# Hybrid decoder layer on eight cores: a new order of the head, and a second layernorm shared out at the end

## The diff under test

In the head, rows of x_prev are loaded first: each of the first four weight loads waits for one more odd row block, and the parameters of the scan (`bcflat`) come after two more row blocks. The ada columns are computed as pairs (scale and shift of the same 512 columns), and rows are modulated a quarter of the channels at a time. Two row blocks of x_own are loaded and scaled before the u blocks. The 16 u blocks of x_prev and the 16 of x_own use one reading of w_u. At the end, for the first seven row blocks ScalarE subtracts the mean and divides by the deviation, DVE multiplies by the gain, and the bias has been written into the output ahead of time, to which GpSimd's queue adds the rows on storing; the last row block is finished as before.

```diff
 def fill_order():
 
-    o = [("ada", 0)]
+    tp = lambda own, j: [("tp", own, j, 0), ("tp", own, j, 1)]
+    o = tp(0, 0) + tp(0, 1) + tp(0, 2) + tp(0, 3) + [("ada", 0)]
+    o += tp(0, 4) + tp(0, 5) + tp(0, 6) + tp(0, 7) + [("ada", 1)]
+    o += [("mint", r, g8) for r in range(2) for g8 in range(4)]
+    o += [("ada", 2), ("ada", 3)] + [("lag", i) for i in range(16)]
+    o += [("ada", i) for i in range(4, 8)]
+
+    o += [("u", 0, 0, j) for j in range(8)]
     for j in range(8):
-        o += [("tp", 0, j, 0), ("tp", 0, j, 1)]
-        if j % 2 == 1:
-            o += [("ada", 1 + j // 2)]
-    o += [("lag", i) for i in range(16)] + [("mint", r, g8) for r in range(2) for g8 in range(4)]
-    o += [("ada", i) for i in range(5, 8)]
-
-    n = 0
-    for n2 in range(2):
-        for j in range(8):
-            o += [("u", 0, n2, j)]
-            if n % 2 == 1:
-                o += [("tp", 1, n // 2, 0), ("tp", 1, n // 2, 1)]
-            n += 1
+        o += [("u", 0, 1, j)]
+        if j in (0, 2, 4, 5):
+            o += tp(1, {0: 0, 2: 1, 4: 2, 5: 3}[j])
 
     n = 0
     for n2 in range(2):
         for j in range(8):
             o += [("u", 1, n2, j)]
-            b, r = n * 3 // 8, n * 3 % 8
-            if r < 3:
-                o += [("ug", 0, b)]
-            elif r < 6:
-                o += [("s", 0, b), ("r2", 0, b)]
+            if n < 4:
+                o += tp(1, 4 + n)
+            elif n >= 4:
+                b, r = (n - 4) // 2, (n - 4) % 2
+                if r == 0:
+                    o += [("ug", 0, b)]
+                else:
+                    o += [("s", 0, b), ("r2", 0, b)]
             n += 1
...
-        return [("ada", name[1] // 4, name[1] % 4, c) for c in range(2)]
+        return [("ada", 1 - name[1] % 2, name[1] // 2, c) for c in range(2)]
...
-        return [("u", name[1], name[2], c) for c in range(2)]
+        return [("u", name[2], c) for c in range(2)]
...
-                        if n2 == 0 and j % 4 == 0:
-                            e.wait_ge(mod_done, 32 * own + 16 * (j // 4) + kc + 1)
+                        if own and n2 == 0 and j % 4 == 0:
+                            e.wait_ge(mod_done, 32 + 16 * (j // 4) + kc + 1)
+                        elif n2 == 0 and j % 4 == 0:
+                            e.wait_ge(mod_done, 8 * (kc // 4) + 4 * (j // 4) + kc % 4 + 1)
                         ins = e.matmul(bk, lhsT=src[:, kc, j * 128:(j + 1) * 128], rhs=w[kc // 8][:, kc % 8, :], start=(kc == 0), stop=(kc == 15))
...
             fun(m8, den, AF.Exp)
+            write_row(0, 0)
             fun(sin1, f1_, AF.Sin, scale=SIN_SCALE)
             fun(cos1, tA, AF.Sin, scale=-SIN_SCALE, bias=HALF_PI)
             fun(tse, f1_, AF.Sin, scale=SIN_SCALE)
             fun(tce, tA, AF.Sin, scale=-SIN_SCALE, bias=HALF_PI)
+            write_row(0, 1)
...
+                    if i == 15:
+                        write_row(1, 0)
+                        write_row(1, 1)
...
             for j in range(8):
                 sqrt_var(24 + j + 1, j)
+                if j < 7:
+                    e.wait_ge(row_ready, 8 + j + 1)
+                    e.activation(out=xr[j][:, :], in_=xr[j][:, :], func=AF.Identity, scale=rstd[:, j:j + 1], bias=nmr[:, j:j + 1]).then_inc(on_done, 1)
...
+            e.wait_ge(ident_in, 32)
+            step(e.tensor_copy(out=identb[:], in_=identf[:]))
+            norm_stats(0, 0)
...
+            for j in range(4, 8):
+                norm_stats(0, j)
+                norm_scale(0, j)
...
+            def scale_of(g):
+
+                ks = slice(4 * g, 4 * g + 4)
+                for i in (2 * g, 2 * g + 1):
+                    e.wait_ge(*gone(("ada", i)))
+                step(tt(modA[:, 0, ks], modA[:, 0, ks], bcol[:, 4 * g:4 * g + 4], ALU.add))
+                step(tt(modA[:, 1, ks], modA[:, 1, ks], bcol[:, 16 + 4 * g:16 + 4 * g + 4], ALU.add))
+                step(ts(sc1p[:, ks], modA[:, 1, ks], 1.0, op0=ALU.add))
+                if g == 0:
+                    for j in range(8):
+                        for q in range(2):
+                            e.wait_ge(*gone(("tp", 0, j, q)))
+                for h in range(2):
+                    for kc in range(4 * g, 4 * g + 4):
+                        v = hpT[:, kc, h * 512:(h + 1) * 512]
+                        ts(v, v, sc1p[:, kc:kc + 1], modA[:, 0, kc:kc + 1], ALU.mult, ALU.add).then_inc(mod_done, 1)
+
             gh = [slice(0, 16), slice(16, 32)]
-            lane = 2
-            for src, dst, k0, nk, neg, fin in (((cre, cim), (Cre, Cimn), 0, 9, True, ctab_done), (bb, Rm, 9, 8, False, rm_done)):
-                for c in range(2):
-                    norm_stats(0, lane)
-                    cprod(dst[0], dst[1], src, k0, nk, gh[c], neg, fin)
-                    norm_scale(0, lane)
-                    lane += 1
-            for j in (6, 7):
-                norm_stats(0, j)
-                norm_scale(0, j)
+            cprod(Rm[0], Rm[1], bb, 9, 8, gh[0], False, rm_done)
+            scale_of(0)
+            cprod(Rm[0], Rm[1], bb, 9, 8, gh[1], False, rm_done)
+            e.wait_ge(rm_done, 2)
+            cprod(Cre, Cimn, (cre, cim), 0, 9, gh[0], True, ctab_done)
+            scale_of(1)
+            cprod(Cre, Cimn, (cre, cim), 0, 9, gh[1], True, ctab_done)
...
+            def modulate(h):
+
+                for j in range(4 * h, 4 * h + 4):
+                    for q in range(2):
+                        e.wait_ge(*gone(("tp", 1, j, q)))
+                for kc in range(16):
+                    v = HT[:, kc, h * 512:(h + 1) * 512]
+                    ts(v, v, sc1p[:, kc:kc + 1], modA[:, 0, kc:kc + 1], ALU.mult, ALU.add).then_inc(mod_done, 1)
...
+            def scale_row(j):
+
+                e.wait_ge(ln2_in, 32)
+                e.wait_ge(on_done, j + 1)
+                tt(xr[j][:, :], xr[j][:, :], ln2[0], ALU.mult).then_inc(row_scaled, 1)
+
             def finish_row(j):
-                e.wait_ge(ln2_in, 32)
                 for c in range(2):
                     cs = slice(c * 1024, (c + 1) * 1024)
                     gain_bias(xr[j][:, cs], j, ln2[0][:, cs], ln2[1][:, cs]).then_inc(ob_done, 1)
...
+                    if name[1] == 5:
+                        scale_of(2)
+                    elif name[1] == 7:
+                        scale_of(3)
+                        e.wait_ge(mod_done, 32)
+                        for j in range(8):
+                            ins = e.tensor_copy(out=tail[:, :, 2 * j:2 * j + 2], in_=hpT[:, :, j * 128 + 126:j * 128 + 128])
+                        ins.then_inc(tail_done, 1)
+                elif kind == "tp":
+                    own, j, q = name[1:]
+                    if own and q == 1:
+                        if j % 4 == 3:
+                            modulate(j // 4)
+                        if j == 4:
+                            frac(0)
+                        if j < 6:
+                            norm_stats(1, j + 2)
+                            norm_scale(1, j + 2)
...
                             row_norm(j)
-                            finish_row(j)
+                            if j == 7:
+                                finish_row(j)
+                        elif j > 0 and (j >= 4 and nb == 0 or j < 4 and nb == 2):
+                            scale_row(j - 1)
...
-            for u in UNITS:
+            for i, u in enumerate(UNITS):
+                if i < 4:
+                    e.wait_ge(x_in[1], 16 * (i + 1))
+                elif u == ("up", 0):
+                    e.wait_ge(x_in[1], 96)
                 s, need, before = WPLAN[u]
                 if before is not None:
                     e.wait_ge(*full(before))
                 d = wslot[s][:, 0:2048] if u[0] == "wp" else wslot[s]
                 e.dma_start(out=d, in_=src(u)).then_inc(wld[s], 16)
+            e.wait_ge(shift_stored, 112)
+            for j in range(7):
+                e.wait_ge(row_scaled, j + 1)
+                for c in range(2):
+                    cs = slice(c * 1024, (c + 1) * 1024)
+                    e.dma_start(out=outv[:, j, cs], in_=xr[j][:, cs], accum_op=ALU.add).then_inc(out_stored, 16)
...
             dma(xt[0], xviews[0][:, 0, :], x_in[0])
             dma(xt[1], xviews[0][:, 1, :], x_in[1])
-            dma(bcflat, bc_d, bc_in)
             dma(skip[0:16, :], skip_d, skip_in)
             for j in range(2, 8):
                 e.wait_ge(nbf_ready, j - 1)
                 dma(xt[j % 2], xviews[0][:, j, :], x_in[j % 2])
+                if j == 3:
+                    dma(bcflat, bc_d, bc_in)
+            for j in range(2):
+                e.wait_ge(nbf_ready, 8 + j - 1)
+                dma(xt[j % 2], xviews[1][:, j, :], x_in[j % 2])
             for i in range(8, 16):
                 e.wait_ge(*gone(("lag", i)))
             e.wait_ge(tz_done, 1)
             for k in range(8):
                 n = 128 - 16 * k
                 dma(Tsb[16 * k:16 * k + 16, 16 * k:128, :], Kb[0:16, 0:n, :], t_in)
-            for j in range(8):
```

(50 more changed lines are left out.)

## The program it belongs to

```python
h = layernorm(x) * (1 + sc1) + sh1              # sh1, sc1, g1, sh2, sc2, g2 = silu(c) @ w_ada + b_ada
proj = h @ w_in                                 # u_ssm, u_pool, g_a, g_b
y_a = s5(u_ssm)                                 # state-space scan, gelu, gated product
y_b = (window_means(u_pool) - u_pool) @ w_pool * pool_scale @ w_pool_out
x1 = layernorm(ALPHA * x + g1 * ((sigmoid(g_a) * y_a + sigmoid(g_b) * y_b) @ w_out), ln1_g, ln1_b)
h2 = layernorm(x1) * (1 + sc2) + sh2
out = layernorm(ALPHA * x1 + g2 * (square(relu(h2 @ w_ff1)) @ w_ff2), ln2_g, ln2_b)
```

## The kernel as it stood

| what | before |
|---|---|
| time, median of three (lowest to highest) | 2021.06 us (2020.33 to 2022.12) |
| profiled execution: its time, span of the slowest core | 2026.3 us, 2024.8 us |
| spans of the eight cores | 2008.6 to 2024.8 us |
| TensorE busy | 1768.5 us (87%) |
| VectorE busy | 888.7 us (44%) |
| ScalarE busy | 465.7 us (23%) |
| DMA, software queue (weights): share of 16 engines, MB | 52.9%, 168.31 MB |
| DMA, hardware queue (rows, stores, spills) | 10.9%, 61.26 MB |

### Profiler output for the unedited kernel

How to read it: one execution, slowest core, us unless ns; L and a number is a source line. 1 busy time by engine, 2 the same in 40 slices (tenths; PEclk the granted TensorE clock), 3 DMA queues, 4 the chain that set the end, 5 groups by cost and what they waited for, 6 DMA issues and landing times.

```text
span 2024.8 us, 25658 instructions; the slowest of 8 cores (2008.6 to 2024.8 us)
## 1 busy us (share of the span) xinstructions
PE 1768.5 (87%) x9568; PEld 857.4 (42%) x9568; DVE 888.7 (44%) x1475; ACT 465.7 (23%) x705; POOL 85.4 (4%) x165
## 2 busy tenths in 40 slices
PE   0125599898999998999999999999999999999993
PEld 0124344454444443444445444444444444444441
DVE  3782445665544422322566753311232113311588
ACT  2138266423544311111026110011000110011000
POOL 0000000000000000000000000000000000000000
PEclk9996799998988999999999999999999999999996
DMA  9556964688755899887827798575346443465521
GB/s 187 131 117 99 217 136 64 100 129 146 121 110 102 147 202 195 137 147 137 163 46 110 118 146 123 81 114 82 52 74 104 72 74 58 70 101 79 117 86 73
DMA packets 45481, 231.21 MB, mean 114 GB/s; under 512 B 5424, under 2 KB 9904, under 8 KB 21344
## 3 DMA queue, kind: packets, MB, share of 16 engines
q0 software_dynamic: 23184, 168.31, 52.9%
q1 hardware_dynamic: 22176, 61.26, 10.9%
HBM read 379.89 MB, written 16.78 MB: 196 GB/s over the span
## 4 chain that ended last, share of the span: by engine, by line
PE 73%; DVE 11%; DMA 8%; issue 4%; ACT 3%; SPq 0%; DVEq 0%; ACTq 0%; POOLq 0%
PE bank L475 66%; DVE s_arena L868 6%; PE bank L534 3%; DMA s_arena<-x_prev 3%; DVE s_arena L876 2%; DMA s_arena<-spill 2%; DMA s_arena<-x_own 1%; DMA s_arena<-w_u 1%; DVE s_stat L881 1%; PE bank L570 1%; DMA spill<-s_arena 1%; DVE s_rstat L1118 1%; ACT s_arena L665 1%; PE bank L568 1%; PE bank L482 1%
## 5 line engine op out<-in xcount | busy, mean ns | idle before, releaser
L475 PE MATMUL bank<-s_arena 128*128 128x512 bf16 x6688 | 1471.3, 382 | 20.5 <-DVE s_arena L868 17.4
L475 PEld LDWEIGHTS bank<-s_arena 128*128 128x128 bf16 x6688 | 656.5, 98 | 810.9 <-issue 45.3
L868 DVE TENSOR_TENSOR s_arena<-s_arena 128x512 f32<-128x512 f32 (+11 forms) x361 | 274.3, 773 | 67.7 <-DMA s_arena<-spill 29.5
L868 DVE TENSOR_TENSOR s_arena<-bank,s_arena 128x512 f32<-128x512 f32 (+2 forms) x208 | 145.0, 710 | 254.3 <-PE bank L475 228.0
L840 ACT ACTIVATE s_modbc<-bank 128x512 bf16<-128x512 f32 x128 | 76.7, 600 | 701.6 <-PE bank L475 671.5
L868 DVE TENSOR_TENSOR s_arena<-s_modbc 128x512 bf16<-128x512 bf16 x128 | 54.4, 426 | 326.1 <-ACT s_modbc L840 323.3
L868 DVE TENSOR_TENSOR s_arena<-s_arena,bank 128x512 f32<-128x512 f32 x64 | 44.0, 688 | 247.5 <-ACT s_arena L822 137.6
L482 PE MATMUL bank<-s_identb,s_arena 128*128 128x128 bf16 x384 | 32.6, 253 | 116.5 <-ACT s_arena L665 116.5
L534 PE MATMUL bank<-s_arena 128*128 128x512 bf16 x512 | 120.7, 395 | 15.0 <-DMA s_arena<-w_u 14.7
L822 ACT ACTIVATE s_arena<-bank 128x512 f32<-128x512 f32 x64 | 38.1, 597 | 204.5 <-PE bank L475 177.2
L534 PEld LDWEIGHTS bank<-s_arena 128*128 128x128 bf16 x512 | 50.8, 101 | 76.7 <-issue 24.4
(11 more groups left out here) (110 smaller groups left out, 758.4 us busy)
## 6 DMA issues: line engine op xcount, KB each, us to landing
s_arena<-w_ff POOLq DMA_DIRECT2D x64, 1024.0 KB, 10.9
s_arena<-w_adh POOLq DMA_DIRECT2D x32, 1024.0 KB, 14.2
s_arena<-w_ada POOLq DMA_DIRECT2D x16, 1024.0 KB, 16.6
s_arena<-x_own SPq DMA_DIRECT2D x16, 1024.0 KB, 16.0
s_arena<-x_prev SPq DMA_DIRECT2D x8, 1024.0 KB, 13.7
s_arena<-w_u POOLq DMA_DIRECT2D x8, 1024.0 KB, 24.7
s_arena<-w_gb POOLq DMA_DIRECT2D x8, 1024.0 KB, 11.7
spill<-s_arena SPq DMA_DIRECT2D x32, 256.0 KB, 7.8
```

The lines of the kernel that those rows point to most:

```text
L475: ins = e.matmul(bk[:, 0:ncol], lhsT=lhs(kc), rhs=rhs(kc), start=(kc == 0), stop=(kc == nk - 1))
L868: return e.tensor_tensor(out=out, in0=a, in1=b, op=op)
```

## Measured

Faster: a run takes 1.2% less time than it did.

The changed kernel took 1998.12 us (median; lowest 1995.25) where the kernel before, on the same chip, took 2021.59: a ratio of 0.9877, 95% interval 0.9858 to 0.9897, some 25 us less. One of its four executions (2108.39 us) and some of those in the experiments fell into a slower state, at a lower granted clock on one die; the ratios, and the medians given for the experiments, leave these out. The forecast was 1968 us. The profiled execution took 1998.18 us; its slowest core, core 7, has a span of 1996.6 us.

What follows compares the result with a forecast made beforehand. TensorE was taken to bound most of the run, with transfers holding the head and DVE the tail. From 2021 us, 37 us for the head and 16 us for the tail were subtracted, giving 1968 us, range 1950 to 1990.

Steps and rivals of the forecast that it cites:

- the head: Start of the kernel up to the up blocks: 31 us from an earlier u start plus 6 us of x_own waits, 37 us.
- the end: Tail, bounded by DVE: about 2.4 us less per row, 17 us over seven, DVE at TensorE's pace; 16 us gained.
- The direction: Whole kernel: chance of faster 0.91, within 0.2% 0.02, slower 0.07; the change acts only at the two ends.
- The start of the u blocks: In the head: lags end near 175 us instead of 188, products start near 193 instead of 224.54; 31 us gained.
- The u phase: w_u read once, two x_own rows loaded before it: 6 us saved of waits of 12.23 and 16.41 us.
- The rival: In the tail: adding stores take 30 us per 1 MB row instead of 14, ending near 2082 us; chance of slower 0.07.

## Afterwards

### Why the prediction was wrong

**The outcome.** The change made the kernel 25 us faster (ratio 0.9877), where 53 had been forecast: 37 from the head and 16 from the end. Nearly all of it comes from the end: with the new end alone on the old head the kernel took 2002.36 us, a ratio of 0.9890 (0.9871 to 0.9908). The head gave 3 to 5 us, which the intervals don't tell from nothing. The main cause is that the new order, like the old one, leaves the last ada blocks (products that give shift and scale) behind the lag blocks (products for the scan's tables) in TensorE's order, so that the weight queue, with five slots, can ask for nothing during 46.75 us and the DMA idles for 22 of them. With ada blocks 4 and 5 put ahead of the lags, and nothing else changed, the first product of the u blocks came at 177.8 us instead of 215.6 (each on the slowest core; without a break from 189.7) and the kernel took 1975.35 us, a ratio of 0.9776 (0.9740 to 0.9811).

**The direction, and that the ends are what the change touches: right.** Between the first up block and TensorE's last product core 7 took 1623.4 us before and 1621.8 after.

**The end: right in kind, a little small.** The forecast was that four passes of 1.28 us a row become one product of about 2.8 us, ScalarE takes the scaling, and VectorE keeps up with TensorE, 16 us in all. The product took 2.29 us, ScalarE 2.10 us beside it. VectorE's time from one of the last row blocks to the next fell from 16.0 us to between 13.1 and 13.3, below the 13.9 us that TensorE's 64 products of a row block take, and the time from TensorE's last product to the end of the span fell from 33.3 to 13.3 us. The term that was mis-sized is the product: with 2.29 us in place of 2.8, seven rows give 7 x (4 x 1.28 - 2.29) = 19.8 us. What is left is the last row block: its additions and statistics, its four passes, which were not moved, and its store. This is the end of the chain of waits after the change (start, length, what):

```profile
1987.18 0.28 DVE s_mv L1148
...
1987.54 0.21 ACT s_sdv L658
...
1988.33 1.20 DVE s_arena L883
...
1989.62 2.49 DVE s_arena L883 x2
...
1992.20 1.28 DVE s_arena L883
```

**The start of the u blocks: the step that failed.** The forecast put it at 193 us, by having the lags end near 175 and w_u follow the last ada weights. The lags did end nearly there: ScalarE read the last of them at 178.0 us. But the 18 us from 175 to 193 us cost the weights as if most of them could be loaded while the lags ran. The slots were taken, and the last three ada units and w_u were issued only from 167.15 us on, into a DMA that was then full for 48 us and moved 8.4 MB in them, at 174 GB/s; at that rate 18 us carry some 3 MB (an estimate from these two figures). The same wait stood in the trace of before: on core 7 the weight queue waited 35.48 us for TensorE before its issue at 193.70 us. The forecast took the DMA's wait for w_u from the chain without asking when the queue had issued it. Holding back the rows of x_own that share those 48 us moved the start on core 7 from 215.6 only to 208.4 us: contention with them is the lesser part.

**The u phase (from the first u block to the first up block): a gain forecast where TensorE had hardly waited.** Of the waits of 12.23 and 16.41 us for x_own on the chain, 6 us were counted as saved. TensorE's own waits in that phase, by what ended them (us in total, times, longest), show that it had hardly stood still. Before, core 7, 224.7 to 364.8 us (the first line of each list is the wait ahead of the phase):

```profile
PE bank L534 <- DMA s_arena<-w_u: 15.6, 1, 15.6
PE bank L482 <- ACT s_arena L665: 4.7, 2, 4.0
PE bank L556 <- ACT s_arena L778: 4.2, 1, 4.2
PE bank L534 <- ACT s_arena L764: 0.4, 1, 0.4
```

After, the same core, 215.5 to 361.5 us:

```profile
PE bank L539 <- DMA s_arena<-w_u: 14.5, 1, 14.5
PE bank L539 <- DVE s_arena L880: 5.8, 1, 5.8
PE bank L485 <- ACT s_arena L670: 5.0, 1, 5.0
PE bank L561 <- ACT s_arena L782: 3.2, 2, 1.6
```

Within the phase TensorE waited 9.3 us before and 14.0 after: the last rows of x_own are now transposed between the first u blocks of x_own itself, and TensorE waits for row block 6, counted from 0, to be scaled (5.0 us) and, after row block 7, for the modulation of the second half (5.8 us). Before, one transposition that came 4 us late tied the chain to x_own, while TensorE was busy for 28.0 of the 28.6 us of those two waits. By TensorE's list at most the 4.7 us of waits for scaled rows were there to be saved. The clock added a little: TensorE's busy time in the phase rose from 130.7 to 131.8 us. Busy time of the phase in two stretches after, with the granted clock in the third column from the end:

```profile
215.50:280.00 64.50, 64.43 (x336) 30.78 (x337) 14.71 (x38) 21.88 (x28) 0.53 (x1) 0.96 0.40 100
280.00:313.20 33.20, 22.47 (x130) 11.39 (x128) 12.77 (x35) 21.85 (x29) 0.00 (x0) 0.79 0.11 40
```

In the second stretch, the one with the waits, the mean granted clock is 0.79, between the levels of 1.2 and 2.4 GHz (0.5 and 1.0), and the 16 products of a u block take up to 6.02 us instead of 3.62. That w_u is read once spared DMA (share 0.28 over the phase instead of 0.56), but no product of the phase had waited for its second reading.

**The rival: adding stores that are too slow.** The forecast's way to a slower kernel was that the adding stores take 30 us for a row block of 1 MB. It did not come to pass. A row block's two stores of 512 KB took about 7 us each to land, 8.6 at most, issued a microsecond apart, and the next row block came 8 to 13 us later.

### What to carry to other kernels

Where a chain of waits names a transfer, look up when that transfer was issued and what the issue had waited for: with few buffers, a consumer placed far back in one engine's order holds back every load behind it, and moving that consumer may be worth more than reordering the loads (some 20 us against 3 to 5 us here). A transfer on the chain is time to gain only as far as the engine that bounds the stage stood still in it; its own list of waits gives the bound. When work is taken off an engine that lags behind at the end, count it per row against the rate of the engine it follows, up to the last piece, which remains.

### What the runs showed of the hardware

The stores that add take longer than plain ones of the same size (issues between 1900 us and the end, after: queue, count, size, median us to landing):

```profile
out<-s_arena POOLq DMA_DIRECT2D x14, 512.0 KB, 7.1
out<-s_arena SPq DMA_DIRECT2D x2, 512.0 KB, 2.7
```

7.1 against 2.7 us; single adding stores took up to 8.6. "DMA: Bandwidth & Descriptors" of the Trainium skill, section "SWDGE vs HWDGE vs iDMA", ties accumulating transfers to GpSimd's queue. The adding stores here do come from that queue, and the plain ones from SyncE's, so the two rows don't tell the cost of the addition from that of the queue. The product of a row block on VectorE in one instruction of 2048 columns took 2.29 us, where four of 512 columns at 0.69 make 2.77.
